# First convolved feed-forward: gate and up of five tiles evicted together, then both convolved; weight splits at other places

### Which function is being tuned?

```python
D_FF = 2816
def conv_ffn(h, w_up, conv_w, conv_b, w_down):
    L = h.shape[1]
    u = h @ w_up                                  # 1024 -> 2 * 2816
    up = jnp.pad(u, ((0, 0), (CONV_WIDTH - 1, 0), (0, 0)))
    u = conv_b + sum(conv_w[j] * up[:, j:j + L] for j in range(CONV_WIDTH))   # CONV_WIDTH = 3
    gate, val = jnp.split(u, 2, axis=-1)
    return (jax.nn.silu(gate) * val) @ w_down
```

### What does the change do?

For the first five tiles of the first part, VectorE evicts gate and up one after the other and then convolves gate and up. ScalarE makes the first taps of both before SiLU. The other tiles keep their order. The splits of the weights of units 5 to 11 come at other places among ScalarE's operations: the key is (tile, place), and there are now four places in each of the five tiles. VectorE's loop over pairs of tiles is written out in this part.

```diff
+    PAIRED = 5
@@ act_ffn
                 if step < 5:
-                    m = {(0, 1): 5, (0, 2): 6, (1, 1): 7, (2, 0): 8, (2, 2): 9, (3, 1): 10, (4, 0): 11}.get((step, at))
+                    m = {(0, 2): 5, (0, 3): 6, (1, 3): 7, (2, 2): 8, (3, 1): 9, (4, 0): 10, (4, 1): 11}.get((step, at))
                 else:
                     m = {0: 2 * step + 2, 1: 2 * step + 3}.get(at)
+            def act_tap_u(it, n, a, f):
+                act.wait_ge(unit_read, later(n, it, 2 * a + 2))
+                nc.scalar.activation(u_conv[:, 0:w], u_buf[:, 2:2 + w], ACT.Identity, scale=tap(inv - 2, 2, f + FT),
+                                     bias=tap(inv - 2, 3, f + FT)).then_inc(conv_tap, 1)
...
+                        if skewed and 2 * it + a < PAIRED:
+                            act_tap_u(it, n, a, f)
+                            ahead(n, 2 * it + a, 1)
                         act.wait_ge(conv_done, (2 * (cb + f0 + a) + 1) + 4 * it)
                         nc.scalar.activation(g_act[:, 0:w], g_conv[:, 0:w], ACT.Silu).then_inc(silu_done, 1)
...
                     if skewed:
-                        ahead(n, 2 * it + a, 1)
+                        ahead(n, 2 * it + a, 2 if 2 * it + a < PAIRED else 1)
...
-                    if blk > 1:
-                        act.wait_ge(unit_read, later(n, it, 2 * a + 2))
-                        nc.scalar.activation(u_conv[:, 0:w], u_buf[:, 2:2 + w], ACT.Identity, scale=tap(inv - 2, 2, f + FT),
-                                             bias=tap(inv - 2, 3, f + FT)).then_inc(conv_tap, 1)
+                    if blk > 1 and not (skewed and 2 * it + a < PAIRED):
+                        act_tap_u(it, n, a, f)
...
                     nc.scalar.activation(h_hi[:, a + 2 * it, 0:w], hid[:, 0:w], ACT.Copy).then_inc(hid_hi, 1)
                     if skewed:
-                        ahead(n, 2 * it + a, 2)
+                        ahead(n, 2 * it + a, 3)
@@ dve_ffn
+                    paired = s == S_CF0 and pi == 0 and 2 * it + a < PAIRED
+                    for b in range(2):
+                        evict(it, n, a, b)
+                        if blk > 1 and not paired:
+                            convolve(it, a, b, f0, f)
+                    if paired:
+                        convolve(it, a, 0, f0, f)
+                        convolve(it, a, 1, f0, f)
...
-            run_loop(dve, nt // 2, up)
+            if s == S_CF0 and pi == 0:
+                for it in range(nt // 2):
+                    up(it)
+            else:
+                run_loop(dve, nt // 2, up)
```

More of the change, by code:

```diff
@@ L1161, in dve_ffn, with evict, convolve, up @@
         for pi, (f0, nt) in enumerate(PARTS):
-            def up(it, n=n, f0=f0):
+            def evict(it, n, a, b):
+                m = n + 2 * a + b
+                buf = (g_buf, u_buf)[b]
+                dst = buf[:, 2:2 + w] if blk > 1 else buf[:, 0:w]
+                dve.wait_ge(unit_summed, later(m, it, 1))
+                nc.vector.tensor_tensor(sv(dst, blk), psv(m % 4, blk), r, ALU.mult).then_inc(unit_read, 1)
+            def convolve(it, a, b, f0, f):
+                buf, cv_ = ((g_buf, g_conv), (u_buf, u_conv))[b]
+                ci = (2 * (cb + f0 + a) + b + 1) + 4 * it
+                ft = f + FT if b else f
+                dve.wait_ge(conv_tap, ci)
+                nc.vector.scalar_tensor_tensor(cv_[:, 0:w], buf[:, 1:1 + w], tap(inv - 2, 1, ft), cv_[:, 0:w],
+                                               ALU.mult, ALU.add).then_inc(conv_mid, 1)
+                dve.wait_ge(conv_mid, ci)
+                nc.vector.scalar_tensor_tensor(cv_[:, 0:w], buf[:, 0:w], tap(inv - 2, 0, ft), cv_[:, 0:w],
+                                               ALU.mult, ALU.add).then_inc(conv_done, 1)
+            def up(it, n=n, f0=f0, pi=pi):
                 for a in range(2):
```

### What does the profiler show before the change?

One profiled execution on the slowest core, in us unless ns is written; L12 is line 12 of the kernel. 1 busy time (PEld: TensorE's weight loads), 2 busy tenths in 40 slices (PEclk: granted clock), 3 DMA queues, 4 the chain that ended last, 5 costly groups with the idle time before them and its releaser, 6 DMA issues.

```text
span 2336.9 us, 34803 instructions
## 1 busy us (share of the span) xinstructions
PE 2255.2 (97%) x13485; PEld 1959.4 (84%) x13485; DVE 1109.9 (47%) x1639; ACT 878.6 (38%) x1674; POOL 981.3 (42%) x747
## 2 busy tenths in 40 slices
PE   8999999999999999999999999999999968999998
PEld 6888887778787788888797878999999948989897
DVE  5313135536544532231467655762635487626255
ACT  4323234432443432222354546442423344424234
POOL 4445454442382354545451114144444412444443
PEclk9999999999999999999999999999999979999999
DMA  5333333231352233333220113123332211233232
GB/s 158 99 91 99 91 90 100 73 88 39 90 160 66 69 94 99 90 98 92 85 78 26 33 37 100 37 81 91 90 88 86 76 40 46 91 105 93 91 91 72
DMA packets 336225, 194.06 MB, mean 83 GB/s; under 512 B 7357, under 2 KB 327506, under 8 KB 336098
## 3 DMA queue, kind: packets, MB, share of 16 engines
q1 hardware_dynamic: 335570, 191.13, 28.0%
q10 hardware_dynamic: 528, 1.19, 0.2%
HBM read 190.20 MB, written 2.10 MB: 82 GB/s over the span
## 4 chain that ended last, share of the span: by engine, by line
PE 85%; DVE 7%; issue 5%; ACT 2%; POOL 1%; DMA 0%; DVEq 0%; POOLq 0%; SPq 0%; ACTq 0%
PE PS L631 22%; PE PS L633 22%; PE PS L635 22%; PE PS L2481 2%; PE PS L2499 2%; PE PS L937 2%; PE PS L938 2%; PE PS L939 2%; PE PS L2535 1%; PE PS L2553 1%; POOL w_lo L556 1%; PE PS L654 1%; PE PS L1558 1%; PE PS L1559 1%; PE PS L1560 1%
## 5 line engine op out<-in xcount | busy, mean ns | idle before, releaser
L556 POOL TENSOR_TENSOR w_lo<-raw,w_hi 128x512 fp32r<-128x512 f32 (+2 forms) x713 | 941.9, 1343 | 1301.6 <-ACT w_hi L571 1301.6
L571 ACT ACTIVATE w_hi<-raw 128x512 fp32r<-128x512 f32 (+2 forms) x713 | 397.0, 605 | 803.8 <-PE PS L635 687.0
L631 PE MATMUL PS<-XHI,w_hi 128*128 128x264 f32 (+2 forms) x2056 | 542.2, 321 | 22.0 <-DVE XLO L734 13.8
L633 PE MATMUL PS<-XLO,w_hi 128*128 128x264 f32 (+2 forms) x2056 | 534.3, 317 | 0.0
L635 PE MATMUL PS<-XHI,w_lo 128*128 128x264 f32 (+2 forms) x2056 | 533.3, 317 | 0.0
L631 PEld LDWEIGHTS PS<-XHI,w_hi 128*128 128x128 f32 x2056 | 342.7, 190 | 57.3 <-issue 18.9
L635 PEld LDWEIGHTS PS<-XHI,w_lo 128*128 128x128 f32 x2056 | 341.7, 190 | 25.6
L633 PEld LDWEIGHTS PS<-XLO,w_hi 128*128 128x128 f32 x2056 | 341.2, 190 | 25.8 <-issue 1.0
L631 PE MATMUL PS<-h_hi,w_hi 128*128 128x512 f32 (+1 forms) x704 | 210.5, 340 | 1.7 <-DVE h_lo L1188 1.6
L633 PE MATMUL PS<-h_lo,w_hi 128*128 128x512 f32 (+1 forms) x704 | 210.7, 340 | 0.0
L635 PE MATMUL PS<-h_hi,w_lo 128*128 128x512 f32 (+1 forms) x704 | 210.2, 339 | 0.0
(11 more groups left out here) (401 smaller groups left out, 3378.9 us busy)
## 6 DMA issues: line engine op xcount, KB each, us to landing
raw<-in_ffn_w_up SPq DMA_DIRECT2D x132, 512.0 KB, 3.8
raw<-in_ffn_w_down SPq DMA_DIRECT2D x70, 512.0 KB, 3.8
raw<-in_ffn_w_gate SPq DMA_DIRECT2D x44, 512.0 KB, 3.8
raw<-in_w_in SPq DMA_DIRECT2D x25, 512.0 KB, 3.7
raw<-in_ffn_w_down SPq DMA_DIRECT2D x24, 384.0 KB, 3.4
raw<-in_xattn_w_kv SPq DMA_DIRECT2D x16, 512.0 KB, 3.9
raw<-in_w_out SPq DMA_DIRECT2D x8, 512.0 KB, 3.9
raw<-in_xattn_w_q SPq DMA_DIRECT2D x8, 512.0 KB, 4.0
```

Source lines behind the costliest of these rows:

```text
L556: ins = nc.gpsimd.tensor_tensor(d, r, h.bitcast(F32), ALU.subtract)
L571: ins = nc.scalar.activation(d, r, ACT.Copy)
L631: nc.tensor.matmul(ps, wh, ahi(k)[:, c:c + w], start=(k == 0), stop=False)
L633: nc.tensor.matmul(ps, wh, alo(k)[:, c:c + w], start=False, stop=False)
```

### How fast was the old version?

| | |
|---|---|
| median of 3 runs | 2348.3 us (2343.06 to 2349.26) |
| the profiled execution, its own time | 2338.8 us |
| its span | 2336.9 us |
| mean granted TensorE clock | 0.983 |
| PE busy | 2255.2 us, 97% of the span |
| DVE, ACT, POOL busy | 47%, 38%, 42% of the span |
| PE's share of the chain that ended last | 85% |

### What was expected?

The prediction took TensorE to bound the kernel and the changed stage. It subtracted 1.9 + 3.2 + 2.5 = 7.6 us from 2348.3 us, giving about 2340.5 us, range 2334 to 2346.

### Did it help?

The edit hardly moved the run time (-0.4%).

| | before | after |
|---|---|---|
| median | 2340.73 us (20 runs, 2337.57 to 2349.5) | 2332.39 us (20 runs, 2324.62 to 2343.29) |
| span of the profiled execution | 2336.9 us | 2329.1 us |
| mean granted TensorE clock | 0.983 | 0.985 |
| PE waits for a weight's split, 1480 to 1620 us | 5.1 us, two times | none |

The ratio is 0.996 with a 95% interval of 0.9949 to 0.9972, that is 6.6 to 11.9 us less. The kernel before has 20 runs now, the first three among them, and their median lies 7.6 us under that of those three.

A forecast was written before the change was run, and what follows sets the result against it.

The forecast's parts named there:

- two waits for a weight's split: TensorE in the changed stage: gaps of 1.86 us near 1522 and 3.23 us near 1543, both forecast to go.
- the lower clock behind the second: TensorE after the wait near 1543: granted clock at 0.56 for some 5 us, costing 2.5 us.
- a chain of tiles that is too slow: Splits are late because ScalarE issues them between tile steps and tiles run late, 9.6 to 11.6 us each on VectorE.
- the strongest way to slower: ScalarE sits on a slot's release, the last residue comes late, a new 4 us wait: 2353 us; slower 0.04.
- How long a paired tile takes: On VectorE, with gate and up evicted together: some 7.5 to 8.5 us where GpSimd slows an operation.
- VectorE waiting for TensorE by tile 3: In the changed stage: VectorE catches up by tile 3, as TensorE brings a tile's two products every 11.7 us.
- 1.9 + 3.2 + 2.5 = 7.6 us: The most to be won in the stage: shorter wait 1.9, longer wait 3.2, slow clock 2.5 us.
- the longer wait and its slow clock: TensorE, 1539 to 1550: 47 missing matmuls are 5.7 us, 3.2 the wait and 2.5 the slow clock.
- TensorE is busy throughout behind the stage: Downstream of the stage: TensorE has no slack, so the 7.6 us gain reaches the end, about 2340.5 us.

### Why the prediction had the mechanism and missed the time

The change made the kernel faster by 0.4% (ratio 0.996, 0.9949 to 0.9972), and the main cause is the order of a tile's work on VectorE. When gate and up are evicted together, ScalarE makes the tap of up while VectorE convolves gate, and the first four tiles take 7.0 to 8.7 us each instead of 9.6 to 11.6. The measure is the time of the stage, from VectorE's first eviction of gate to its third eviction of the down stage: 97.73 us before and 89.26 us after, 8.47 us less. With the new order in four tiles and VectorE's loops kept it was 7.82 us less. With the splits of the weights (their high copies on ScalarE and low parts on GpSimd) put back to their old places, and all else as in the whole change, it was the same 8.47 us less. The loop written out alone gave 3.36 us, and splits moved alone, in the old order, cost 3.07 us.

*Where the loss sat.* The prediction said that TensorE lost time in this stage at two waits for a weight's split, 1.86 and 3.23 us, and at the lower clock behind the second. Right: both waits are gone, and the clock stands at 1.00 throughout the stage.

*Why the splits were late.* It said that they stand in a chain of tiles that is too slow. Right, and this is the point that a reader could doubt. With the old order and the splits moved to timely places, all the waits for splits went, but TensorE then waited 7.4 us for the low parts of the last two tiles, and the kernel took 2346.09 us against 2341.97 us for the kernel before (the median of 29 runs taken with it). The last low part of a stage cannot come before its chain has run; the late splits had only shown that shortage earlier. With the new order and the splits at their old places the stage took the same 89.26 us as with the whole change, though ScalarE then sat 12.7 us waiting for slots, where it sits 6.8 us with the new places. The prediction had named such waits of ScalarE as the strongest way to slower; the longest was 4.18 us, and it cost nothing.

*How long a paired tile takes.* It said 7.5 to 8.5 us; the first was 7.0, the next three 8.3 to 8.7. It had VectorE waiting for TensorE by tile 3, counted from 0; that came at tile 4, 3.01 us. Small misses that cost nothing.

*What it did not price.* The written-out loop of VectorE. The prediction gave it no word, yet alone it shortened the stage by 3.36 us, some 0.5 us in each of the six tiles that had been in the loop. Beside the new order it is nearly all hidden: with the loops kept, and four paired tiles in place of five, the stage is only 0.65 us longer.

*The size of the gain.* The prediction summed 1.9 + 3.2 + 2.5 = 7.6 us and called this the most that could be won. The stage gave 8.47 us. Counted between 1485 and 1590 in seven stretches of 15 us, the kernel before had 801 matmul records and the kernel after 873, and 72 at 125 per 15 us are 8.6 us. Of the 72, 50 lie between 1530 and 1560, 6.0 us for the longer wait and its slow clock, where the prediction had 5.7; 18 lie between 1515 and 1530, 2.2 us, where it had 1.9; and 4 lie in the first and the last stretch, 0.5 us, where it had nothing. What made those 4 was not tried.

*The time.* This is the step that failed. The prediction took 2348.3 us, the median of three runs, as what the gain is subtracted from, and said 2340.5 us with a range of 2334 to 2346. The kernel before has a median of 2340.73 us over 20 runs, 7.6 us lower, as much as the forecast gain itself; 2340.73 less the forecast 7.6 us would be 2333.1, and 2332.39 was measured. That the first three runs came out so high was bad luck: two of them lie at 2348 us or above, where only seven of all 49 runs of this kernel do. But the sign that the base was high stood in the table of the profile: the profiled execution took 2338.8 us, 4 us under the lowest of the three runs. It was left out of the sum and of the range.

*The way to the end.* A second step was wrong, with less effect. The prediction said that TensorE is busy throughout behind the stage, so that the gain reaches the end whole. Between 1850 and 1950 us of the profile before, mostly in the pooling mixer, TensorE was busy only 65 us of 100, at a mean granted clock of 0.78, and a part of the gain went back there. The span is only 7.8 us shorter, though the stage began 0.5 us earlier (without a cause in the change) and ended 9.0 us earlier, and the whole feed-forward ended 9.1 us earlier (the first product with its output norm starts at 1873.27 before and at 1864.20 after). The first split of the last feed-forward's input comes 8.2 us earlier, so 0.9 us had gone back by then; before and then after:

```profile
1935.23 0.73 ACT L723 ACTIVATE XHI<-X,cols 128x516 fp32r<-128x516 f32 x1 [4.36 <-DVE X L1234]
```

```profile
1927.02 0.73 ACT L723 ACTIVATE XHI<-X,cols 128x516 fp32r<-128x516 f32 x1 [4.36 <-DVE X L1257]
```

By 1950 another 0.4 us had gone. It is not so in one execution alone: between 1850 and 1950 the lead over the profile before also shrank by 1.5 us with the splits at their old places and by 1.1 us with the loops kept. What makes it was not tried. That the 7.8 us of the two spans lie so near the forecast 7.6 us is partly luck: more was won in the stage than forecast, and some was given back.

### What carries over to other kernels?

When a bounding engine waits for something that another engine issues between the steps of a longer chain, compare the chain's total with the bounding engine's first: here the eight tiles took 87.1 us in a row (1490.17 to 1577.22), while TensorE needs the last low part after about 79 us (with the loops kept it was ready 79.2 us after the first gate eviction, and TensorE had waited 0.35 us for it). Where the chain has no slack, as here, moving the late item only moved the wait; once the chain was shorter, where the item stood hardly mattered. Before subtracting a gain of 0.3% from a measured time, ask how sure the base is: three runs that spread over 6 us do not fix it, and a profile that lies outside their spread is a reason to lower the base or to widen the range.

### What did the runs show of the hardware that was not expected?

**The clock far ahead of the change moves a whole run by several microseconds.** The stage begins at 1490.17 and 1489.64 us in the profiles before and after, at 1494.25 with the loop written out alone, and at 1501.09 with the splits moved alone, though none of these edits touches anything ahead of it. A good part of this arises in the token mixer, between 550 and 700. With the splits moved alone, ScalarE's operations come 1.3 us earlier than in the profile before at 547 us and 11.1 us later at 694, and they stay 11 us later up to the stage. With the loop written out alone they come 1.4 us later at 547 and 4.5 us later at 575; the 1.4 us are what is left of 3.0 lost in the first 27 us, as 1.6 came back between 376 and 465. The stretch from 550 to 600, before:

```profile
550.00:600.00 50.00, 49.84 (x251) 39.87 (x250) 31.37 (x51) 14.38 (x26) 6.25 (x5) 0.93 0.13 42
```

With the loop written out alone:

```profile
550.00:600.00 50.00, 49.87 (x241) 40.51 (x240) 29.87 (x50) 12.69 (x22) 5.90 (x4) 0.86 0.14 42
```

With the splits moved alone:

```profile
500.00:550.00 50.00, 50.00 (x294) 41.01 (x294) 32.66 (x60) 10.90 (x18) 19.81 (x14) 0.96 0.27 75
550.00:600.00 50.00, 49.87 (x209) 40.79 (x209) 25.42 (x43) 11.45 (x20) 5.90 (x4) 0.70 0.11 33
```

PE is recorded as busy for all but 0.2 us of 50 in the stretch 550 to 600, and yet it gets through 251, 241 or 209 matmuls, as the granted clock is 0.93, 0.86 or 0.70. So the profile's start of a stage is no measure of an edit behind it. The time of a whole run goes with the clock too: of the 29 later runs of the kernel before, the three above 2348 us had a mean granted clock of 0.977 to 0.979, the eight below 2339 us one of 0.984 or 0.985. The first three runs (2343.06 to 2349.26 us), or two of them, are likely of the former kind; that is inferred, as no clock and no trace of them is kept. The Trainium skill, TensorE: Matmul & The Clock Gate, section "What's actually happening", says that one and the same kernel has, at its start, a different number of matmuls at the lower clock from run to run. In these profiles a difference of that kind lies 550 us into the program, in kernels that are the same up to there.

**A subtraction of GpSimd and a convolution step of VectorE hold each other up; a subtraction and an eviction do not.** After the change, VectorE and then GpSimd:

```profile
1516.12 0.77 DVE L1184 SCALAR_TENSOR_TENSOR g_conv<-g_buf,cols,g_conv 128x528 f32<-128x528 f32 x1
1516.81 1.80 DVE L1181 SCALAR_TENSOR_TENSOR u_conv<-u_buf,cols,u_conv 128x528 f32<-128x528 f32 x1
1518.65 1.68 DVE L1184 SCALAR_TENSOR_TENSOR u_conv<-u_buf,cols,u_conv 128x528 f32<-128x528 f32 x1
```

```profile
1516.60 3.16 POOL L556 TENSOR_TENSOR w_lo<-raw,w_hi 128x512 fp32r<-128x512 f32 x2 [3.37 <-ACT w_hi L571]
1522.35 2.54 POOL L556 TENSOR_TENSOR w_lo<-raw,w_hi 128x512 fp32r<-128x512 f32 x2 [2.59 <-ACT w_hi L571]
```

A step takes 0.77 us alone and 1.68 to 1.80 us when it starts while GpSimd works, and GpSimd's two halves take 3.16 us instead of 2.54. The evictions at 1522.41 and 1533.77, which read their product from the accumulator, run beside GpSimd and keep their 0.70 us. The Trainium skill, SBUF — State Buffer, section "SBUF: two separate sides", states that an operation of VectorE with two inputs in SBUF and one of GpSimd that reads SBUF take a shared pair of ports in turn, and whichever starts second waits; the trace agrees. This is most of why the next three paired tiles took 8.3 to 8.7 us, with a split's low part beside them, and the first 7.0 us, with hardly any: in the third and the fourth tile two or three operations were together 1.9 to 2.0 us longer than alone, in the second two were 1.2 us longer and the first tap came 0.5 us later.
